# Eight modulation vector blocks of a diffusion-transformer block: which engine sums them, and in which order

## The chip, the cores and the metric

The kernel runs on one core of one Trainium2 chip. The metric is the device time of one execution in microseconds (us). All times below are device times or times from one profiled execution, counted from the first instruction of its span.

## What is computed

One block of a transformer on 512 tokens of 2048 channels, all in 32-bit floats:

```
mod = silu(c) @ w_ada + b_ada             # six vectors of 2048: shift 1, scale 1, gate 1, shift 2, scale 2, gate 2
h   = rmsnorm(x) * g_norm_mix * (1 + scale1) + shift1
x   = x + gate1 * (fft2(h).real @ w_out)  # the Fourier mixing, in 4 channel groups
h2  = rmsnorm(x) * g_norm_ffn * (1 + scale2) + shift2
x   = x + gate2 * (relu(h2 @ w_ffn_in) ** 2 @ w_ffn_out)
out = rmsnorm(x) * g_final
```

The change touches only how scale 2 and shift 2 are computed: two products of a vector of 2048 with a matrix of 2048 x 2048 each, 16 MB each in w_ada.

## The kernel before, in words

Every 32-bit product of matrices is made from a high and a low part in three TensorE (PE) passes (`product`). Weights come in 1 MB loads issued by SyncE (SP) into `raw`, a ring of four slots. SP issues its loads in one written order (`loads`, lines 61 to 76) and, before each, waits until the load four before it in that ring has been used up (`consumed`, line 374). So one late reader holds every load behind it, those of other tiles too.

**Blocks.** Scale 2 and shift 2 are cut into eight blocks v = 0 to 7 of 512 columns (`BLOCKS`, even v scale, odd v shift, two blocks for each group of four channel tiles), and each block into four units (v, q) of 512 rows, one load each. A unit is summed either by PE (`block_rows_sum`, line 1469: 16 small products with `silu32` as the weights, into bank 6) or by VectorE (DVE) (`block_unit`, line 1020: four operations of 128x512, each multiplying by a scalar and adding into `acc_b`). Where a block has units of both kinds, PE adds DVE's partial sum with four more small products after its own last unit (here called the share). Then ScalarE (ACT) copies the row out of the bank (`rows_of_block`, line 541), PE turns it (`turn_block`, line 1493), and DVE adds the bias and the gain (`turned_block`, line 896).

**Stage 1, the mixing (units n = 0 to 15).** For each n, PE makes an even part (16 products and 2 of a short tail) and an odd part (16 products) with the weights `mixw`, which come in a ring of four slots of their own and whose sum and difference DVE makes (`mix_sums`, line 943). A slot of `mixw` is free when unit n - 4 is done. ACT copies the result out, DVE updates x (`update_x`, line 994), ACT squares it, PE turns it back (`turn_back`, line 1500), ACT copies that out (`back_copy`, line 600), and GpSimd (POOL) spills it to memory, 1 MB for each of four groups. From n = 10 on each unit's loads are its mixing weights and then two units of the blocks. `BLOCKS_AT` (line 105) says which units PE sums between the even and the odd part of n; DVE sums (0,0), (1,0) and (2,0) at n = 10, 12 and 14, behind the mixing sums of n + 2.

**Between the stages**, PE sums (3,0) and (3,1), adds up the squares, turns the last tile back and spreads the inverse norm. DVE splits the first weights of the feed-forward (`up_low`, line 1038): the loads up 0 and up 1 hold two slots of `raw` from their landing until up_low(1) and up_low(3).

**Stage 2, the prelude of the feed-forward (steps k = 0 to 15).** For each channel tile k, DVE scales (`h2_scaled`), ACT makes the high part (`h2_high`), DVE the low part (`h2_low`), and PE makes 12 products of 128x512 (`up_step`, line 1571). Ahead of step k, PE sums the units that `LATE_BLOCKS` names and turns the block that `LATE_TURN` names; DVE takes the turned block at the step that `LATE_TURNED_AT` names, ahead of its low part of that k. Tiles 4, 8 and 12 need blocks 2 and 3, 4 and 5, 6 and 7. SP's order of loads here is up 0, up 1, (3,0) to (5,3), up 2, (6,0) to (7,3), up 3, and then those of the feed-forward's first period. POOL loads gate 2's weights from its own queue, 1 MB at a time. After the prelude come 15 periods of the feed-forward and the final norm, about 1,290 us, in which no line is touched.

Of the kernel before, what the change touches and what calls it, by code (L numbers as in the profile page):

```python
# [9 lines left out]
def fourier_ffn_block(nc, x, x_turned, c, w_ada, vectors, bias_rows, g_final, w_mix, w_mix_first, w_ffn_in, w_ffn_out,  # L10
# [40 lines left out]
    MU = DT  # L51
# [1 line left out]
    MIX_BANKS = 3  # L53

    BLOCKS = [(j, b) for b in range(DB) for j in (SCALE2, SHIFT2)]
    ROWS_BY_DVE = [(0,)] * 3 + [()] * 5
    rows_by_pe = lambda v: [q for q in range(UK) if q not in ROWS_BY_DVE[v]]

    units = [("seq",)] + [("ada", SCALE1, k) for k in range(DT)]
# [5 lines left out]
    blocks = [("block", v, q) for v in range(len(BLOCKS)) for q in range(UK)]  # L65
# [4 lines left out]
    for n in range(10, MU):  # L70
# [31 lines left out]
    LAST = U0 + PERIODS * PS  # L102
    GATE1_AT = 8
    UPDATED = {9: (0, 1), 10: (2, 3), 11: (4, 5, 6), 12: (7, 8, 9), 13: (10, 11), 14: (12, 13), 15: (14,)}
    BLOCKS_AT = {10: [(0, 1)], 11: [(0, 2), (0, 3)], 12: [(1, 1)], 13: [(1, 2), (1, 3)], 14: [(2, 1)],
                 15: [(2, 2), (2, 3)]}
    BLOCK_BY_DVE_AT = {0: 10, 1: 12, 2: 14}
    BLOCK_ROWS_AT = {0: 11, 1: 13, 2: 15}
    TURN_BLOCK_AT = {0: 12, 1: 14}
    BLOCK_TURNED_AT = {0: 12, 1: 14}  # L110
    LATE_BLOCKS = {1: [(3, 2), (3, 3)], 2: [(4, 0), (4, 1)], 3: [(4, 2), (4, 3)], 4: [(5, 0), (5, 1)],
                   5: [(5, 2), (5, 3)], 7: [(6, 0), (6, 1)], 8: [(6, 2), (6, 3)], 9: [(7, 0), (7, 1)],
                   10: [(7, 2), (7, 3)]}
    LATE_ROWS_AT = {3: 1, 4: 3, 5: 5, 6: 8, 7: 10}
    LATE_TURN = {3: 3, 4: 5, 5: 6, 6: 10, 7: 11}
    LATE_TURNED_AT = {2: 2, 3: 3, 4: 5, 5: 7, 6: 10, 7: 11}
    UP_LATE_AT = {4: 5, 5: 6, 6: 10, 7: 12}
    pe_order = [("ada", SCALE1, k) for k in range(DT) if k % SHARE == SHARE - 1]
    pe_order += [("ada", SHIFT1, k) for k in range(DT) if k not in SHIFT1_BY_DVE]
# [63 lines left out]
    with ExitStack() as ctx:  # L183
# [305 lines left out]
        def _(act):  # L489
# [51 lines left out]
            def rows_of_block(v):  # L541

                if ROWS_BY_DVE[v]:
                    act.wait_ge(block_sum, v + 1)
                else:
                    act.wait_ge(gemv_pe, pe_order.index(("block", v, rows_by_pe(v)[-1])) + 1)
                act.wait_ge(rows_turned, 4 + max(v - 1, 0))
                nc.scalar.activation(block_rows[:, v % 2, :], banks[:, 6, P * (v % 4):P * (v % 4 + 1)], ACT.Copy)\
                    .then_inc(rows_out, 1)
# [238 lines left out]
        def _(dve):  # L788
# [231 lines left out]
            def block_unit(v, q):  # L1020

                u = position[("block", v, q)]
                acc = acc_b[:, v % 2, :]
                dve.wait_ge(raw_full[u % RAW], filled[u])
                if v >= 2:
                    dve.wait_ge(block_sum, v - 1)
                step = UK * dve_blocks.index(("block", v, q))
                for i in range(UK):
                    k = UK * q + i
                    source = raw[:, u % RAW, COLS * i:COLS * (i + 1)]  # L1030
                    if i == 0 and q == ROWS_BY_DVE[v][0]:
                        nc.vector.tensor_scalar(acc, source, silu[:, k:k + 1], None, ALU.mult).then_inc(block_step, 1)
                    else:
                        dve.wait_ge(block_step, step + i)
                        nc.vector.scalar_tensor_tensor(acc, source, silu[:, k:k + 1], acc,
                                                       ALU.mult, ALU.add).then_inc(block_step, 1)
# [18 lines left out]
            def h2_low(k):  # L1055

                dve.wait_ge(h2_hi, k + 1)
                nc.vector.scalar_tensor_tensor(acts[:, k, 1, :], hmod[:, k % 2, :], mods[:, SHIFT2, k:k + 1],  # L1058
                                               acts[:, k, 0, :].bitcast(F32), ALU.add, ALU.subtract).then_inc(h2_lo, 1)
# [8 lines left out]
            for n in range(MU):  # L1068
                for u in UPDATED.get(n - 1, ()):
                    add_square(u)  # L1070
                for _ in range(2):
                    if gates_left:
                        gemv(GATE1, gates_left.pop(0))
                if n <= GATE1_AT:
                    mix_sums(n + 3)
                elif GATE1_AT + 1 < n < MU - 2:
                    mix_sums(n + 2)
                if n == GATE1_AT + 1:
                    gate_vector()
                for v in range(len(BLOCKS)):  # L1080
                    if BLOCK_BY_DVE_AT.get(v) == n:
                        for q in ROWS_BY_DVE[v]:
                            block_unit(v, q)
                    if BLOCK_TURNED_AT.get(v) == n:
                        turned_block(v)
                for u in UPDATED.get(n, ()):
                    update_x(u)
# [13 lines left out]
            for k in range(DT):  # L1101
                for v in range(len(BLOCKS)):
                    if LATE_TURNED_AT.get(v) == k:
                        turned_block(v)
                if k + 1 < DT:
                    if (k + 1) % GT == 0:
                        dve.wait_ge(mod_step, mods_after(2 * ((k + 1) // GT) + 1))
                    h2_scaled(k + 1)
                h2_low(k)
                for m in range(4, UPS):  # L1110
                    if UP_LATE_AT[m] == k:
                        up_low(m)
# [212 lines left out]
        def _(pe):  # L1325
# [143 lines left out]
            def block_rows_sum(v, q):  # L1469

                u = position[("block", v, q)]
                mine = rows_by_pe(v)
                pe.wait_ge(raw_full[u % RAW], filled[u])
                if q == mine[0]:
                    pe.wait_ge(rows_out, 4 + v)
                for i in range(UK):
                    for a in range(4):
                        mm = nc.tensor.matmul(banks[32 * a:32 * (a + 1), 6, P * (v % 4):P * (v % 4 + 1)],  # L1478
                                              silu32[:, UK * q + i, :],
                                              raw[:, u % RAW, COLS * i + P * a:COLS * i + P * (a + 1)],  # L1480
                                              start=(q == mine[0] and i == 0),
                                              stop=(q == mine[-1] and i == UK - 1 and not ROWS_BY_DVE[v]),
                                              skip_group_check=True)
                mm.then_inc(gemv_pe, 1)
                if q == mine[-1] and ROWS_BY_DVE[v]:
                    pe.wait_ge(block_step, UK * sum(len(ROWS_BY_DVE[i]) for i in range(v + 1)))
                    for a in range(4):
                        mm = nc.tensor.matmul(banks[32 * a:32 * (a + 1), 6, P * (v % 4):P * (v % 4 + 1)],
                                              ones[:, 0:32], acc_b[:, v % 2, P * a:P * (a + 1)],
                                              start=False, stop=True, skip_group_check=True)  # L1490
                    mm.then_inc(block_sum, 1)

            def turn_block(v):

                pe.wait_ge(rows_out, 5 + v)
                pe.wait_ge(mod_step, mods_after(v - 1) - v % 2 if v else MODS_GATE - 1)
                nc.tensor.transpose(banks[:, 7, P * (v % 4):P * (v % 4 + 1)], block_rows[:, v % 2, :], ident[:, :])\
                    .then_inc(rows_turned, 1)
# [30 lines left out]
            for n in range(MU):  # L1529
                turned_now = UPDATED.get(n - 1, ())  # L1530
                pe.wait_ge(w_lo, n + 1)
                if n >= MIX_BANKS:
                    pe.wait_ge(mix_out, n - MIX_BANKS + 1)
                mm = even_part(n, n >= 2)
                if n == GATE1_AT + 1:
                    turn_rows(3, 7)
                for u in turned_now[:1]:
                    turn_back(u)
                for v, q in BLOCKS_AT.get(n, ()):
                    block_rows_sum(v, q)  # L1540
                for v in range(len(BLOCKS)):
                    if TURN_BLOCK_AT.get(v) == n:
                        turn_block(v)
                if n >= 2:
                    mm = odd_part(n, False)
                mm.then_inc(w_used, 1)
                for u in turned_now[1:]:
                    turn_back(u)
                if n == GATE1_AT:
                    pe.wait_ge(gemv_step, SCALE1_STEPS + SHIFT1_STEPS + DT)  # L1550
                    add_share(6, acc_s, True).then_inc(gate_sum, 1)
# [2 lines left out]
            turn_back(MU - 2)  # L1554
            block_rows_sum(3, 1)
            turn_block(2)
            pe.wait_ge(square_added, MU - 3)
            pe.wait_ge(square_made, MU)
            for t in range(TT):
# [180 lines left out]
```

## Time and profile before

| | us |
|---|---|
| three timed executions | 1656.57, 1661.64, 1663.57 |
| their median | 1661.64 |
| the profiled execution's own time | 1659.18 |
| its span, first to last instruction | 1657.3 |
| mean granted TensorE clock, share of full | 0.988 |

The profile is of one execution. Busy times are sums over an engine; "idle before" is the time an engine stood still just before an instruction, with the engine or DMA that ended it. A row of a timeline has start, duration, engine, line, operation, tiles and count, and in brackets such an idle time. A time span over a whole stage contains what several engines do side by side, so only what PE waits for, and what the waits ahead of PE depend on, moves the end.

### The profile page before, as it was taken

To read this page: it belongs to the slowest core of one execution; us is meant where nothing else is said; L and a number is where in the kernel's file an instruction comes from. 1 tells how busy PE (TensorE), PEld (TensorE's weight loads), DVE (VectorE), ACT (ScalarE), POOL (GpSimd) and SP (SyncE) were. 2 spreads that over 40 slices of the span, in tenths; PEclk is the share of its full clock that TensorE was granted. 3 is DMA by queue.
4 is the path that set the end of the run, shared out by engine and by line. 5 is a ranking of instruction groups with operands and counts; after the bars stand their busy time and mean duration, and the time that the engine had idled before them with its cause. 6 is when DMAs were issued, how large, how long until landed. Compare 5 with 4: busy or idle time off the path is not lost.

```text
span 1657.3 us, 20535 instructions
## 1 busy us (share of the span) xinstructions
PE 1591.6 (96%) x8056; PEld 1304.4 (79%) x8056; DVE 1228.7 (74%) x1199; ACT 545.6 (33%) x661; POOL 17.6 (1%) x30
## 2 busy tenths in 40 slices
PE   6899888899999999999999999999999999999997
PEld 4668777678888888888888888888888888888875
DVE  6748675348888888886868686868686867777878
ACT  5410023123232333333333333333333333333342
POOL 0000000000000000000000000000000000000000
PEclk9999999899999999999999999999999999999998
DMA  9999967972525353432323232323232222223252
GB/s 345 367 400 371 405 240 273 365 259 102 203 102 203 106 199 119 161 109 95 118 84 126 76 127 83 119 93 109 101 101 101 101 101 101 101 101 102 102 203 102
DMA packets 103666, 276.69 MB, mean 167 GB/s; under 512 B 4380, under 2 KB 5692, under 8 KB 92220
## 3 DMA queue, kind: packets, MB, share of 16 engines
q1 hardware_dynamic: 99872, 253.85, 42.1%
q0 software_dynamic: 3600, 22.06, 3.7%
q8 instruction: 38, 0.62, 0.2%
q14 instruction: 12, 0.10, 0.0%
q10 hardware_dynamic: 144, 0.07, 0.0%
HBM read 267.57 MB, written 8.39 MB: 167 GB/s over the span
## 4 chain that ended last, share of the span: by engine, by line
PE 89%; DMA 6%; DVE 4%; ACT 1%; issue 0%; SPq 0%; DVEq 0%
PE banks L1328 16%; PE banks L1329 16%; PE banks L1330 16%; PE banks L1627 11%; PE banks L1625 11%; PE banks L1629 11%; DMA mixw<-in_w_mix 3%; DMA raw<-in_w_ada 3%; PE banks L1456 2%; PE banks L1464 2%; PE banks L1478 1%; DMA xres<-in_x 0%; DVE acc_a L840 0%; DVE mixw L947 0%; PE banks L1458 0%
## 5 line engine op out<-in xcount | busy, mean ns | idle before, releaser
L1169 DVE TENSOR_TENSOR stp<-raw,stp 128x1024 fp32r<-128x1024 f32 x330 | 402.2, 1223 | 156.7 <-ACT stp L711 154.1
L711 ACT ACTIVATE stp<-raw 128x1024 fp32r<-128x1024 f32 x330 | 343.2, 1054 | 523.2 <-PE banks L1330 233.0
L1328 PE MATMUL banks<-acts,stp 128*128 128x512 f32 x1024 | 402.2, 393 | 9.6 <-DVE acts L1058 9.6
L1329 PE MATMUL banks<-acts,stp 128*128 128x512 f32 x1024 | 400.6, 391 | 0.0
L1330 PE MATMUL banks<-acts,stp 128*128 128x512 f32 x1024 | 400.6, 391 | 0.0
L1625 PE MATMUL banks<-stp,hid 128*128 128x512 f32 x840 | 326.8, 389 | 0.0
L1629 PE MATMUL banks<-stp,hid 128*128 128x512 f32 x840 | 326.8, 389 | 0.0
L1627 PE MATMUL banks<-stp,hid 128*128 128x512 f32 x840 | 326.8, 389 | 0.0
L1188 DVE TENSOR_TENSOR dacc<-dacc,banks 128x1024 f32<-128x1024 f32 x202 | 245.5, 1215 | 14.2 <-PE banks L1629 14.2
L1328 PEld LDWEIGHTS banks<-acts,stp 128*128 128x128 f32 x1024 | 193.4, 189 | 52.5 <-DVE acts L1058 7.9
L1330 PEld LDWEIGHTS banks<-acts,stp 128*128 128x128 f32 x1024 | 193.5, 189 | 40.6
L1329 PEld LDWEIGHTS banks<-acts,stp 128*128 128x128 f32 x1024 | 193.6, 189 | 39.8
L1625 PEld LDWEIGHTS banks<-stp,hid 128*128 128x128 f32 x840 | 157.6, 188 | 33.0 <-DVE stp L1169 0.2
L1629 PEld LDWEIGHTS banks<-stp,hid 128*128 128x128 f32 x840 | 157.7, 188 | 32.8
L1627 PEld LDWEIGHTS banks<-stp,hid 128*128 128x128 f32 x840 | 157.7, 188 | 32.6
L689 ACT ACTIVATE hid<-hsum 128x512 fp32r<-128x512 f32 x45 | 28.5, 633 | 138.0 <-DVE hsum L1132 93.5
L840 DVE SCALAR_TENSOR_TENSOR acc_s<-raw,silu,acc_s 128x2048 f32<-128x2048 f32 x26 | 61.1, 2349 | 5.6 <-DMA raw<-in_w_ada 4.5
L1120 DVE TENSOR_TENSOR sq<-sq 128x1024 f32<-128x1024 f32 x32 | 37.9, 1222 | 31.3 <-ACT sq L677 31.3
L1456 PE MATMUL banks<-freq,mixw 128*128 128x257 f32 x256 | 59.0, 384 | 1.0 <-DVE f L983 0.9
L689 ACT ACTIVATE hid<-sq 128x512 fp32r<-128x512 f32 x60 | 37.4, 623 | 68.4 <-DVE sq L1129 62.4
L1464 PE MATMUL banks<-freq,mixw 128*128 128x255 f32 x256 | 58.8, 383 | 0.9 <-DVE mixw L950 0.9
L1145 DVE TENSOR_TENSOR raw<-raw 128x1024 f32<-128x1024 f32 x30 | 36.7, 1223 | 29.4 <-DMA raw<-in_w_ffn_out 29.4
(187 smaller groups left out, 1246.2 us busy)
## 6 DMA issues: line engine op xcount, KB each, us to landing
raw<-in_w_ada SPq DMA_DIRECT2D x80, 1024.0 KB, 8.5
raw<-in_w_ffn_in SPq DMA_DIRECT2D x64, 1024.0 KB, 6.5
raw<-in_w_ffn_out SPq DMA_DIRECT2D x64, 1024.0 KB, 5.0
mixw<-in_w_mix SPq DMA_DIRECT2D x16, 1024.0 KB, 12.9
gate_w<-in_w_ada POOLq DMA_DIRECT2D x16, 1024.0 KB, 5.0
xres<-in_x SPq DMA_DIRECT2D x4, 1024.0 KB, 10.4
xt<-in_x_turned SPq DMA_DIRECT2D x4, 1024.0 KB, 16.3
xmix_d<-back POOLq DMA_DIRECT2D x4, 1024.0 KB, 9.9
```

The costliest lines, as they stand in the source:

```text
L689: nc.scalar.activation(hid[:, a, :, 0, :], quarters[a], ACT.Copy).then_inc(h_hi, 1)
L711: nc.scalar.activation(stp[:, slot, 0, :, :], source.rearrange("p (a n) -> p a n", a=2), ACT.Copy).then_inc(w_hi, 1)
L1169: nc.vector.tensor_tensor(stp[:, slot, 1, :, :], source.rearrange("p (a n) -> p a n", a=2), stp[:, slot, 0, :, :].bitcast(F32), ALU.subtra ...
L1188: nc.vector.tensor_tensor(dst, dst, banks[:, b:b + 2, :], ALU.add).then_inc(d_read, 1)
L1328: nc.tensor.matmul(bank, w_hi_ap, m_hi, start=first, stop=False)
L1329: nc.tensor.matmul(bank, w_hi_ap, m_lo, start=False, stop=False)
L1330: return nc.tensor.matmul(bank, w_lo_ap, m_hi, start=False, stop=last)
L1456: nc.tensor.matmul(bank, mixw[n % MIX_SLOTS][:, 0, i, :], freq[:, i, 0:EVEN], start=(first and i == 0), stop=False, skip_group_check=True)
L1464: mm = nc.tensor.matmul(banks[:, n % MIX_BANKS, EVEN:N], mixw[n % MIX_SLOTS][:, 1, i, :], freq[:, i, EVEN:N], start=(first and i == 0), st ...
L1625: nc.tensor.matmul(banks[:, b + tt, :], hid[:, q, kk, 0, tok], stp[:, slot, 0, kk, :], start=(kk == 0 and q not in (2, 3, 6)), stop=False, ...
L1627: nc.tensor.matmul(banks[:, b + tt, :], hid[:, q, kk, 0, tok], stp[:, slot, 1, kk, :], start=False, stop=False, skip_group_check=True)
L1629: mm = nc.tensor.matmul(banks[:, b + tt, :], hid[:, q, kk, 1, tok], stp[:, slot, 0, kk, :], start=False, stop=kk == HALF_T - 1, skip_group ...
```

## The change

The first four blocks are summed on PE alone, in the order of their loads: at n = 10 to 15 one unit between the even and the odd part and one after the odd part, then (3,0), (3,1) and (3,2) after the loop. Of each of the last four blocks, DVE sums q = 0 and 1 and PE q = 2 and 3. DVE's eight units stand in stage 2 behind its low part of k = 0 to 5, 8 and 9 (`LATE_BY_DVE`). The turns and what follows them move to other steps. The calls of `mix_sums`, and the order of the loads, are as before.

```diff
-    ROWS_BY_DVE = [(0,)] * 3 + [()] * 5
+    ROWS_BY_DVE = [()] * 4 + [(0, 1)] * 4
...
-    BLOCKS_AT = {10: [(0, 1)], 11: [(0, 2), (0, 3)], 12: [(1, 1)], 13: [(1, 2), (1, 3)], 14: [(2, 1)],
-                 15: [(2, 2), (2, 3)]}
-    BLOCK_BY_DVE_AT = {0: 10, 1: 12, 2: 14}
+    BLOCKS_AT = {n: blocks[2 * (n - 10):2 * (n - 9)] for n in range(10, MU)}
...
-    LATE_BLOCKS = {1: [(3, 2), (3, 3)], 2: [(4, 0), (4, 1)], 3: [(4, 2), (4, 3)], 4: [(5, 0), (5, 1)],
-                   5: [(5, 2), (5, 3)], 7: [(6, 0), (6, 1)], 8: [(6, 2), (6, 3)], 9: [(7, 0), (7, 1)],
-                   10: [(7, 2), (7, 3)]}
+    LATE_BLOCKS = {1: [(3, 3)], 2: [(4, 2)], 3: [(4, 3)], 4: [(5, 2)], 5: [(5, 3)], 7: [(6, 2)], 8: [(6, 3)], 9: [(7, 2)],
+                   10: [(7, 3)]}
+    LATE_BY_DVE = {0: (4, 0), 1: (4, 1), 2: (5, 0), 3: (5, 1), 4: (6, 0), 5: (6, 1), 8: (7, 0), 9: (7, 1)}
     LATE_ROWS_AT = {3: 1, 4: 3, 5: 5, 6: 8, 7: 10}
-    LATE_TURN = {3: 3, 4: 5, 5: 6, 6: 10, 7: 11}
-    LATE_TURNED_AT = {2: 2, 3: 3, 4: 5, 5: 7, 6: 10, 7: 11}
+    LATE_TURN = {3: 2, 4: 4, 5: 6, 6: 9, 7: 11}
+    LATE_TURNED_AT = {2: 1, 3: 2, 4: 5, 5: 7, 6: 9, 7: 11}
...
                 if ROWS_BY_DVE[v]:
-                    act.wait_ge(block_sum, v + 1)
+                    act.wait_ge(block_sum, v - 3)
...
                 dve.wait_ge(raw_full[u % RAW], filled[u])
-                if v >= 2:
-                    dve.wait_ge(block_sum, v - 1)
+                if q == 0 and v >= 6:
+                    dve.wait_ge(block_sum, v - 5)
...
                 for v in range(len(BLOCKS)):
-                    if BLOCK_BY_DVE_AT.get(v) == n:
-                        for q in ROWS_BY_DVE[v]:
-                            block_unit(v, q)
                     if BLOCK_TURNED_AT.get(v) == n:
                         turned_block(v)
...
                 h2_low(k)
+                if k in LATE_BY_DVE:
+                    block_unit(*LATE_BY_DVE[k])
...
-                for v, q in BLOCKS_AT.get(n, ()):
+                for kind, v, q in BLOCKS_AT.get(n, ())[:1]:
                     block_rows_sum(v, q)
...
                 mm.then_inc(w_used, 1)
+                for kind, v, q in BLOCKS_AT.get(n, ())[1:]:
+                    block_rows_sum(v, q)
...
             block_rows_sum(3, 1)
             turn_block(2)
+            block_rows_sum(3, 2)
```

## Rows read from the trace of the kernel before

**Rows 1.** The page: the span, and the chain that ended last.

```profile
span 1657.3 us, 20535 instructions
...
PE 89%; DMA 6%; DVE 4%; ACT 1%; issue 0%; SPq 0%; DVEq 0%
```

**Rows 2.** Busy time in two stretches: stage 1 from n = 10, stage 2.

```profile
205.00:274.40 69.40, 63.26 (x575) 53.74 (x573) 52.81 (x86) 21.58 (x38) 2.35 (x3) 0.98 0.72 268
...
291.60:357.40 65.80, 56.52 (x713) 43.47 (x713) 20.19 (x34) 11.57 (x20) 2.92 (x3) 0.91 0.99 361
```

**Rows 3.** What SP's queue waited for, 205 to 358 us (total, times, longest).

```profile
SPq L391 <- DVE acc_b L1035: 53.6, 3, 20.1
```

**Rows 4.** Timeline of PE, n = 10 to the squares (start, duration).

```profile
209.42 1.08 PE L1478 MATMUL banks<-raw,silu 128*32 128x128 f32 x32
210.43 3.71 PE L1464 MATMUL banks<-freq,mixw 128*128 128x255 f32 x16
...
220.62 0.40 PE L1488 MATMUL banks<-acc_b,ones 128*32 128x128 f32 x8
...
247.81 4.27 PE L1464 MATMUL banks<-freq,mixw 128*128 128x255 f32 x16
...
273.78 0.60 PE L1506 MATMUL banks<-ident,xnew 128*128 128x128 f32 x4
277.79 1.08 PE L1478 MATMUL banks<-raw,silu 128*32 128x128 f32 x32 [3.41 <-DMA raw<-in_w_ada]
...
281.68 0.28 PE L1561 MATMUL banks<-ones,square_sum 128*128 128x1 f32 x2
```

**Rows 5.** Timeline of SP's issues; then PE's waits for DVE's update, 205 to 358 us.

```profile
215.98 1.25 SPq L391 DMA_DIRECT2D raw<-in_w_ada  x2
...
PE banks L1506 <- DVE xnew L1007: 6.1, 3, 3.6
```

**Rows 6.** Timeline of DVE: its unit (0,0), the operation behind it, and a mixing sum.

```profile
213.11 0.48 DVE L1032 TENSOR_SCALAR acc_b<-raw,silu 128x512 f32<-128x512 f32 x1
213.63 2.33 DVE L1035 SCALAR_TENSOR_TENSOR acc_b<-raw,silu,acc_b 128x512 f32<-128x512 f32 x3
215.87 0.75 DVE L1000 SCALAR_TENSOR_TENSOR half_new<-xnew,mods,xt 128x512 f32<-128x512 f32 x1
...
236.91 1.23 DVE L947 TENSOR_TENSOR mixw<-mixw 128x1024 f32<-128x1024 f32 x1 [1.29 <-DMA mixw<-in_w_mix]
```

**Rows 7.** Busy DMA: a stretch of stage 2, with the rate at its end.

```profile
290.00:318.00 28.00, 22.36 (x249) 16.73 (x253) 7.38 (x13) 4.57 (x8) 2.92 (x3) 0.82 1.04 382
```

**Rows 8.** SP's loads of w_ada, 289 to 345 us: time to landing.

```profile
DMA to landing us min/median/max: 5.0/8.4/13.7
```

**Rows 9.** Timeline of DVE: up_low(3), up_low(5); the group of all its low parts.

```profile
288.04 1.23 DVE L1042 TENSOR_TENSOR stp<-raw,stp 128x1024 fp32r<-128x1024 f32 x1 [1.19 <-ACT stp L618]
...
328.92 1.22 DVE L1042 TENSOR_TENSOR stp<-raw,stp 128x1024 fp32r<-128x1024 f32 x1
...
L1058 DVE SCALAR_TENSOR_TENSOR acts<-hmod,mods,acts 128x512 fp32r<-128x512 f32 x16 | 12.0, 747 | 12.7 <-ACT acts L625 12.4
```

**Rows 10.** Timeline of PE in stage 2: the unit (4,1), steps 2, 5 and 11, the first period.

```profile
304.82 1.08 PE L1478 MATMUL banks<-raw,silu 128*32 128x128 f32 x32 [1.98 <-DMA raw<-in_w_ada]
305.83 0.50 PE L1328 MATMUL banks<-acts,stp 128*128 128x512 f32 x1
...
326.61 0.50 PE L1328 MATMUL banks<-acts,stp 128*128 128x512 f32 x1 [1.78 <-DVE acts L1058]
...
357.42 0.50 PE L1328 MATMUL banks<-acts,stp 128*128 128x512 f32 x1 [1.70 <-DVE acts L1058]
...
376.59 0.39 PE L1625 MATMUL banks<-stp,hid 128*128 128x512 f32 x1
```

**Rows 11.** Two stretches behind such waits, with the clock.

```profile
314.00:317.00 3.00, 3.00 (x8) 2.32 (x8) 0.71 (x2) 0.72 (x1) 0.00 (x0) 0.50 1.06 388
...
327.50:331.00 3.50, 3.50 (x10) 2.69 (x9) 2.64 (x4) 0.82 (x2) 0.00 (x0) 0.51 1.03 375
```

## The prediction

> **What bounds the kernel now.** I read the chain of waits first, then the time windows, then the queue of SP, then the timelines. 89% of the chain that ended last is PE [rows 1], so time is won only where PE waits, works or runs at its lower clock. The change touches only 205 to 358 us; what follows is moved as a whole. In stage 1 from n = 10, PE is busy 63.3 of 69.4 us, in stage 2 56.5 of 65.8 us, at 0.91 of its clock, and there the DMA engines are busy 99% [rows 2]. The reader is to see that these are two different stages: PE bound with a slack DMA (0.72), and DMA and PE side by side.
>
> SP's queue says where the DMA's slack comes from: 53.6 us in three waits for DVE's units (0,0), (1,0), (2,0) [rows 3]. Unit (0,0) starts on DVE at 213.11, when the mixing sum ahead of it is done, the operation behind it at 215.87 (2.8 us for a unit), and SP issues at 215.98 [rows 5, 6]. Two of the loads held behind it are mixing weights: those of n = 14 are summed at 236.91, after a wait for their load [rows 6]. The updates of x stand behind that sum on DVE, and three times, 6.1 us in all, PE waits for an update [rows 5]. One clock fall follows: an odd part takes 4.27 us at 247.81 where it takes 3.71 at 210.43 [rows 4].
>
> **Stage 1, part by part.** Removed: DVE's three units, 3 x 2.8 us ahead of the updates, and three shares on PE, some 0.33 us each (220.62, 0.40 us with its tail [rows 4]). Added on PE: three units. A unit takes 1.0 us (209.42 to 210.43 [rows 4]). Moved: at n = 10, 12 and 14 the first unit now frees its slot when PE comes to it, between the even and the odd part, about 210.4 for (0,0) against 215.98: 5.6 us earlier. SP then issues the second load only after the odd part, but that was waiting too. So the weights of n = 13 and 14 land some 3 us or more before their old times, and nothing in the order of DVE stands before the updates but sums whose data are there. I take all 6.1 us of PE's waits as gone, and the clock loss with them: 0.6 us from the row above, as much again for the units ahead of it, 1.2. (Bounds: nothing of the 6.1, if the loads stay late; all, plus 1 us more of clock. I take the upper end, since the release is 5.6 us earlier and the longest of these waits is 3.6.) The last odd part ends at 273.78 now [rows 4]. Then: 273.8 - 6.1 - 1.2 + 2.0 (two of the three added units; (2,3) moves behind the odd part, and so does not count) - 1.0 (shares) = 267.5.
>
> **Between the stages.** Now PE waits 3.41 us for unit (3,0), which it starts at 277.79, about 1 us more for (3,1), and starts the squares at 281.68 [rows 4]. After the change (2,3) is done at 268.5, and only then SP may issue (3,1); (3,2) follows it, since up_low(1) has long run. A load that finds the DMA empty lands 5.0 us after its issue [rows 8]; at 382 GB/s 1 MB (1,049 KB) takes 2.74 us [rows 7], so 2.3 us are the lead. (3,1) lands at 273.5, (3,2) at 276.3, and with its 1.0 us the squares start at 277.3: **4.4 us earlier**. What is late next is thus a landing: of 8 us won, half goes back. Everything up to the end of up_low(3), 289.27 [rows 9], hangs on the squares and moves by the same 4.4. Call that end U, and count stage 2 from it: now step 2 starts at U + 16.6, step 5 at U + 37.3, step 11 at U + 68.2 [rows 10]. From step 11 on the order is as before (19.2 us to the first period, for seven steps of 2.74 us [rows 10]; DVE's eight units are over by then).
>
> **Stage 2.** PE loses nine of its 18 units here and gains four shares. DVE gains eight units of 2.8 us, each of which first waits for its own landing, with the low part of the next step queued behind it, and PE behind that. Up 1 frees its slot only at U, so the loads (3,3), (4,0), (4,1), (4,2) leave together. On the DMA are also POOL's last spill and its first load for gate 2. Six transfers from U + 0.5: (4,2) lands at U + 16.9. The same count of five gives U + 14.2 for (4,1) before the change, and PE took it up at 304.82, U + 15.6 [rows 10]; so I add half of that misfit, U + 17.6. That the spill and the gate come in between is read from this misfit. The Trainium skill, "DMA: Bandwidth & Descriptors", section "Queues, rings and completion order", says that each DMA engine goes round between the queues that have work, packet by packet; by a strict order of issue the gate load would stand behind (4,2), and step 2 and the sum would be 2.7 us earlier.
>
> Block 3 must be turned before step 2 now (step 3 before), behind (4,2) on PE. From landing to step: 1.0 for the unit, 0.2 for the turn, 1.7 until DVE has scaled and made its low part [rows 10], 2.9. **Step 2 at U + 20.5**. Unit (5,0), two transfers behind (4,2), lands at U + 23.1, DVE has it done at U + 25.9 and the low part of k = 3 at U + 27.3: step 3 there, though PE is free at U + 24.6 (20.5 + 2.74 + 1.0 + 0.33). In series behind (4,2) come (4,3), four units of block 5, up 2 and (6,0): 7 x 2.74, U + 36.8. DVE waits for (6,0) behind the low part of k = 4: 2.8 for the unit, 1.7 for block 4's turn, a scaling and a low part of 0.75 each [rows 9]. **Step 5 at U + 41.3**, 4 us later than now. Then on DVE the unit (6,1) 2.8, up_low(4) 1.2, a scaling and low part 1.4, up_low(5) 1.2: U + 47.9, where up_low(5) now ends at U + 40.9 [rows 9]. Only this frees up 2's slot, and SP has nothing to do until then. Then (6,3), (7,0), (7,1), (7,2): 2.3 + 4 x 2.74, U + 61.2. Step 9 is 2.9 later, U + 64.1, step 10 at + 2.74 + 1.33, U + 68.2, step 11 at + 2.74 + 0.2 + 1.7, **U + 72.8**: 4.6 later than now.
>
> The clock: behind two of PE's waits of 1.7 to 1.8 us it is at 0.50, that is 1.2 GHz, for 3 and 3.5 us [rows 11], some 1.5 us of loss each; both are already in the present 68.2. The new waits (steps 5 and 9, some 4 and 3 us) are longer. I take 2.0 us more on the path, between 0 (hidden, since after a fall PE only catches up with a landing) and 4.5 (three falls). So stage 2 is 6.6 us longer.
>
> **Sum:** - 4.4 + 6.6 = + 2.2 us. Against the profiled execution's own 1659.18 that is 1661.4. The median shown is 2.5 above that execution; the four known times have a mean of 1660.2, and with that as base I forecast 1662.5, **no change that can be told**. About 0.5%, 8.3 us, is what a measurement of this kernel can tell from none. The mixing sums, which the change's few words name, are not touched by the diff: zero.
>
> **Rivals.**
> 1. *Stage 2 stays as long as now.* DVE is busy only 20.2 of 65.8 us there [rows 2], so its units could be covered. Then only - 4.4 is left: 1654.8. Against: DVE is in order, and waits for landings count though they are no work. Still within 0.5%.
> 2. *PE sets stage 2.* Nine units fewer at 0.95 and four shares more: - 7.2, with - 4.4 gives - 11.6, 1647.6, faster by over 0.5%. For it: PE busy 86% there. Against: DMA busy 99%, with the same loads to bring, and SP held by up 2.
> 3. *The ring locks, slower by over 0.5%.* Place: a slot is freed by a DVE unit that itself waits for a landing. One round is 5.0 for a load alone, 2.8 for the unit, 1.4 for the low part, 9.2 us for two units that PE takes as they come, in 5.5. If the rounds of (5,0)/(5,1), (6,0)/(6,1) and (7,0)/(7,1) don't overlap, that is 3 x 3.7 = 11 more: 1672.5. It decides if SP issues (6,0) after up 2 has landed, so that the DMA stands idle. For it: 53.6 us of SP's waits are of this kind now. Against: DVE is done with (5,1) at U + 30.1, so SP can issue (6,0) then, and up 2 lands only at U + 34.0 (17.6 + 6 x 2.74).
> 4. *Stage 1 wins nothing,* since the loads are late for another reason: + 6.6, 1665.8, the same.
>
> **How the numbers follow.** My forecast 0.45, rival 1 0.15, rival 2 0.15, rival 3 0.20, rival 4 0.05. Faster 0.15, same 0.65, slower 0.20. The range reaches from between rivals 1 and 2, 1652, to just short of rival 3, 1671.
>
> **What would show it.** Stage 1: SP's three long waits for DVE gone, no wait of PE for the update, last odd part at about 267.5, squares at about 277.3 behind waits for (3,1) and (3,2). Stage 2: DVE waiting for w_ada's loads in several places, PE waiting some 4 us ahead of step 5 and 3 us for (7,2), the DMA idle for some us before (6,3) is issued, step 11 about 73 to 75 us after up_low(3), at about 358 to 360. Wrong would be: step 11 before 352 (rivals 1 and 2) or after 366 (rival 3), or PE's waits of stage 1 still there.

## The result, and the profile after

Six timed executions took 1667.79 to 1671.06 us, median 1669.1, beside 1661.79 before (six executions). The ratio is 1.0046 with a 95% interval of 1.0028 to 1.0063, so 5 to 10 us slower, and on a second occasion 1.0057 (1.0044 to 1.0071), median 1670.0. Both intervals leave out 1: the change makes the kernel slower, by about half a per cent. The forecast was 1662.5, in a range from 1652 to 1671. The profiled execution took 1668.52 us, its span is 1666.4, 9.1 more than before.

To compare the two traces I count from fixed points. T is PE's first turn back after n = 10's even part, U the end of up_low(3), as in the prediction. The last column is a second profile of the changed kernel, from the run that repeats it further down.

| us | before | changed | changed, second profile |
|---|---|---|---|
| T, from the start | 208.9 | 212.8 | 209.2 |
| T to the end of the last odd part | 64.9 | 59.1 | 59.1 |
| T to the first square sum | 72.8 | 69.1 | 70.2 |
| first square sum to U | 7.6 | 6.5 | 9.1 |
| U to step 1 / 2 / 5 | 9.5 / 16.6 / 37.3 | 13.7 / 21.0 / 42.0 | 13.5 / 21.8 / 43.8 |
| U to step 9 / 11 | 56.3 / 68.2 | 67.4 / 78.3 | 69.4 / 80.2 |

Of the 9.1 us, 3.9 lie ahead of T, where no instruction differs; the second profile has T at 209.2, so that part is variation. The rest is stage 1 won and stage 2 lost: from T to U 4.8 us less and in stage 2 10.2 more in the first profile, 1.1 less and 12.1 more in the second. The two differ from T to U mainly in the square sums. The rows of the first profile, first what SP and PE waited for from 205 to 368 us (total, times, longest), against [rows 3, 5]:

```profile
SPq L389 <- PE banks L1475: 88.3, 20, 13.3
SPq L389 <- DVE acc_b L1033: 27.6, 6, 10.8
...
PE banks L1325 <- DVE acts L1056: 21.1, 7, 5.5
PE banks L1475 <- DMA raw<-in_w_ada: 8.1, 3, 4.7
```

PE's waits for an update of x (6.1 us before) are gone. In their place come 21.1 us of waits for h2's low part, nearly all of them in stage 2. The windows of stage 2, of two stretches in it with an idle DMA (its busy share is the number before the last), and of the square sums in the two profiles:

```profile
290.70:366.70 76.00, 52.67 (x457) 39.04 (x457) 42.16 (x66) 12.09 (x20) 2.92 (x3) 0.84 0.85 309
330.00:336.00 6.00, 5.63 (x14) 4.17 (x15) 5.89 (x9) 2.08 (x3) 0.00 (x0) 0.51 0.05 18
356.00:360.00 4.00, 4.00 (x10) 3.14 (x11) 3.89 (x6) 1.06 (x1) 0.00 (x0) 0.52 0.03 9
...
281.90:288.40 6.50, 5.75 (x40) 5.05 (x36) 2.25 (x5) 1.75 (x3) 0.76 (x1) 0.72 0.08 31
```

```profile
279.40:288.50 9.10, 8.32 (x40) 7.62 (x36) 2.28 (x5) 1.75 (x3) 0.76 (x1) 0.50 0.06 21
```

Before, the DMA was busy 99% of stage 2 and PE 56.5 of 65.8 us [rows 2]. Now both are idler, 85% and 52.7 of 76.0 us, at a clock of 0.84: PE got less work and more waiting. How DVE's units stand in the timeline of the changed kernel, and PE beside them:

```profile
297.64 0.49 DVE L1030 TENSOR_SCALAR acc_b<-raw,silu 128x512 f32<-128x512 f32 x1 [7.03 <-DMA raw<-in_w_ada]
298.16 2.33 DVE L1033 SCALAR_TENSOR_TENSOR acc_b<-raw,silu,acc_b 128x512 f32<-128x512 f32 x3
...
325.87 0.49 DVE L1030 TENSOR_SCALAR acc_b<-raw,silu 128x512 f32<-128x512 f32 x1 [5.32 <-DMA raw<-in_w_ada]
...
335.71 1.22 DVE L1040 TENSOR_TENSOR stp<-raw,stp 128x1024 fp32r<-128x1024 f32 x1
```

```profile
302.14 0.79 PE L1325 MATMUL banks<-acts,stp 128*128 128x512 f32 x1 [5.42 <-DVE acts L1056]
...
306.51 1.08 PE L1475 MATMUL banks<-raw,silu 128*32 128x128 f32 x32
307.52 0.33 PE L1494 MATMUL banks<-ident,block_rows 128*128 128x128 f32 x1
309.43 0.50 PE L1325 MATMUL banks<-acts,stp 128*128 128x512 f32 x1 [1.58 <-DVE acts L1056]
...
330.37 0.80 PE L1325 MATMUL banks<-acts,stp 128*128 128x512 f32 x1 [5.48 <-DVE acts L1056]
...
351.74 1.93 PE L1475 MATMUL banks<-raw,silu 128*32 128x128 f32 x32 [4.72 <-DMA raw<-in_w_ada]
353.61 0.48 PE L1494 MATMUL banks<-ident,block_rows 128*128 128x128 f32 x1
355.86 0.79 PE L1325 MATMUL banks<-acts,stp 128*128 128x512 f32 x1 [1.78 <-DVE acts L1056]
```

The reader is to see three places: step 1 behind DVE's unit (4,0), which waits 7.03 us for its load; step 5 behind (6,0), which waits 5.32; and step 9 behind (7,2), whose load stands in SP's order behind that of (6,3), and this one could go out only when up_low(5) (335.71) had freed up 2's slot (SP's wait for it is 11.8 us, its longest from 300 to 340 us). Behind each wait the products are at half clock (0.79 and 0.80 us for the first one, where it is 0.50 at 309.43).

### The profile page after: what moved, and what is told of

Same layout as the page of the kernel before. It is cut to its first block, busy times and chain, and to the rows that moved or that the text cites. A ratio compares the mean times of both kernels' runs of the same rounds, so it can differ in the third digit from the quotient of the medians.

```text
span 1666.4 us, 20256 instructions
## 1 busy us (share of the span) xinstructions
PE 1591.8 (96%) x7904; PEld 1302.1 (78%) x7904; DVE 1242.6 (75%) x1219; ACT 546.4 (33%) x661; POOL 17.6 (1%) x30
## 4 chain that ended last, share of the span: by engine, by line
PE 88%; DMA 6%; DVE 4%; issue 1%; ACT 0%; SPq 0%; DVEq 0%
PE banks L1325 16%; PE banks L1326 16%; PE banks L1327 16%; PE banks L1627 11%; PE banks L1625 11%; PE banks L1629 11%; DMA raw<-in_w_ada 3%; DMA mixw<-in_w_mix 3%; PE banks L1461 2%; PE banks L1453 2%; DVE acc_s L838 1%; PE banks L1475 1%; PE banks L1342 1%; DVE acc_b L1033 1%; DVE mixw L945 0%
## 5 line engine op out<-in xcount | busy, mean ns | idle before, releaser
L1325 PE MATMUL banks<-acts,stp 128*128 128x512 f32 x1024 | 403.2, 394 | 21.1 <-DVE acts L1056 21.1
L687 ACT ACTIVATE hid<-sq 128x512 fp32r<-128x512 f32 x60 | 37.4, 623 | 68.2 <-DVE sq L1126 62.4
## 6 DMA issues: line engine op xcount, KB each, us to landing
xres<-in_x SPq DMA_DIRECT2D x4, 1024.0 KB, 10.2
```

The lines of the kernel that those rows point to most:

```text
L1325: nc.tensor.matmul(bank, w_hi_ap, m_hi, start=first, stop=False)
```

## The experiments

The differences are against the changed kernel unless said otherwise. All ratios are to the kernel before, run on the same chip. Theory A is that stage 1 wins and DVE's units in stage 2 cost more, by waiting in order for their landings.

**Stage 1 alone.**

```diff
-    ROWS_BY_DVE = [()] * 4 + [(0, 1)] * 4
+    ROWS_BY_DVE = [()] * 8
-    LATE_BY_DVE = {0: (4, 0), 1: (4, 1), 2: (5, 0), 3: (5, 1), 4: (6, 0), 5: (6, 1), 8: (7, 0), 9: (7, 1)}
+    LATE_BY_DVE = {}
...
+    LATE_BLOCKS, LATE_TURN, LATE_TURNED_AT as before, but for (3, 2)
```

> Only the first half of the change: blocks 0 to 3 on PE in the order of the loads, (3,2) ahead of the squares; the last four blocks on PE alone, with the turns where they stood before. Theory A (stage 1 wins, DVE's units in stage 2 cost more): from n = 10 to the end of up_low(3) about 79.5 us as in the changed kernel (84.3 before), stage 2 about 68 us as before, 1657 us in all, 4 to 5 faster than before. Rival B (the new order on PE is no gain, the cost of the changed kernel is in stage 1 or ahead of it): 1661 or more.

Measured: 0.9981 (0.9972 to 0.9990), 3.2 us faster. T to U 75.5 us where it is 80.4 before, stage 2 69.9 us. Theory A holds, since the interval leaves out 1, and B falls; the gain is somewhat smaller than the 4 to 5 expected. The 75.5 us are not typical: with the same stage 1, the first profile of the changed kernel has 75.6, and nine others have 78.8 to 79.4, mostly because in them the square sums run at half clock throughout (9.1 us to U, not 6.5). The kernel before has one profile only (80.4), and the run of stage 2 alone, with the old stage 1, has 79.5. So what stage 1 wins is less certain than stage 2's loss.

**Stage 2 alone** (against the kernel before).

```diff
-    ROWS_BY_DVE = [(0,)] * 3 + [()] * 5
+    ROWS_BY_DVE = [(0,)] * 3 + [()] + [(0, 1)] * 4
+    LATE_BLOCKS (with (3, 2) at k = 1), LATE_BY_DVE, LATE_TURN, LATE_TURNED_AT of the changed kernel
```

> Only the second half: DVE sums (0,0), (1,0), (2,0) in stage 1 as before, and the last four blocks are split between DVE and PE as in the changed kernel. Theory A: up_low(3) to step 11 about 78 us, where it is 68 before and 78.3 after; 1671 to 1673 in all, slower than the changed kernel by what stage 1 won. Rival B: no slower than the changed kernel, 1665 to 1669.

Measured: 1.0038 (1.0025 to 1.0051), 6.3 us slower; U to step 11 78.0 us, as expected. PE's waits from 285 to 370 us:

```profile
PE banks L1330 <- DVE acts L1058: 19.3, 7, 5.0
PE banks L1480 <- DMA raw<-in_w_ada: 4.2, 1, 4.2
```

The mechanism is where theory A has it. Its total of 1671 to 1673 was missed: 1668.85 lies in rival B's range, which had been no slower than the changed kernel. The two halves give - 3.2 + 6.3 = + 3.1, less than the 7.6 and 9.5 of both together; how much of this gap is a joint cost and how much the intervals (1.5 to 3 us to either side) stays open. The clock of the square sums may be a part of it: from them to U it took 6.4 us at 0.71 of the clock in this profile, and 9.1 at 0.50 in the changed kernel's second one (above). No run shows that it is.

**The work of DVE's units, or their waits.**

```diff
                 for i in range(UK):
                     k = UK * q + i
-                    source = raw[:, u % RAW, COLS * i:COLS * (i + 1)]
+                    wide = COLS if i == 0 else 8
+                    source, acc = raw[:, u % RAW, COLS * i:COLS * i + wide], acc_b[:, v % 2, 0:wide]
```

> The changed kernel with three of the four operations of each of DVE's units cut to 8 columns, so that a unit takes about 1.0 us in place of 2.8 and still waits for its load; most of DVE's part of scale 2 and shift 2 is left out. If DVE's wait for the landing, with the next low part behind it, is what costs (theory A): PE still waits ahead of steps 1 and 5, and (7,2) still lands late, about 1.8 us is won at each of three places, 1663 to 1665. If DVE's work costs (rival C): nearly all of stage 2's 10 us comes back, 1658 to 1659.

This kernel leaves out most of DVE's part of the sums. Measured: 1.0031 (1.0020 to 1.0041), median 1667.09, which is outside both forecasts (1663 to 1665, and 1658 to 1659). In the trace the first unit shrinks from 2.8 to 1.2 us, and DVE's wait for it is as long:

```profile
297.47 0.49 DVE L1031 TENSOR_SCALAR acc_b<-raw,silu 128x512 f32<-128x512 f32 x1 [7.04 <-DMA raw<-in_w_ada]
297.99 0.75 DVE L1034 SCALAR_TENSOR_TENSOR acc_b<-raw,silu,acc_b 128x8 f32<-128x8 f32 x3
298.66 0.15 DVE L900 TENSOR_TENSOR mods<-banks,vec_t 128x4 f32<-128x4 f32 x1
```

Some 13 us less work on DVE (8 x 1.6) gives back 2 to 4 us of 7.6 and 9.5; stage 2 still takes 74.6 us, 6.5 more than before, step 1 starts at U + 12.2, step 9 at U + 64.1. The larger part of the cost is thus the wait and not the work, and rival C falls. In stage 2 of the profiles the work is still worth 3.7 to 5.6 us of 10.2 to 12.1.

**The place of (6,0) and (6,1).**

```diff
-    LATE_BY_DVE = {0: (4, 0), 1: (4, 1), 2: (5, 0), 3: (5, 1), 4: (6, 0), 5: (6, 1), 8: (7, 0), 9: (7, 1)}
+    LATE_BY_DVE = {0: (4, 0), 1: (4, 1), 2: (5, 0), 3: (5, 1), 5: (6, 0), 6: (6, 1), 8: (7, 0), 9: (7, 1)}
...
                 h2_low(k)
-                if k in LATE_BY_DVE:
-                    block_unit(*LATE_BY_DVE[k])
                 for m in range(4, UPS):
                     if UP_LATE_AT[m] == k:
                         up_low(m)
+                if k in LATE_BY_DVE:
+                    block_unit(*LATE_BY_DVE[k])
```

> The changed kernel with DVE's units (6,0) and (6,1) a step later, at k = 5 and 6, and every unit of DVE behind up_low of its step, so that neither the low part of k = 5 nor up_low(4) stands behind the landing of (6,0). Theory A (what costs is DVE's wait in order, and through up_low(5) the slot of up 2, behind which the DMA engines were 5% busy from 330 to 336 us): up_low(5) ends about 43 us after up_low(3) in place of 48.5, step 5 at about 37 in place of 42, (7,2) and step 9 about 5 earlier, stage 2 about 73 to 74 in place of 78.3, 1664 in all. Rival F (the loads come no faster): step 9 stays at 67, 1668 to 1669.

Measured: 1.0014 (1.0004 to 1.0025), median 1663.9. Step 5 at U + 36.4, step 9 at U + 62.2, step 11 at U + 73.6: within 1 us of what theory A gave (up_low(5) ends at U + 44.5, 1.5 later than that). up_low(4) now stands ahead of the unit's wait, and up_low(5) starts at 331.74:

```profile
323.98 1.22 DVE L1040 TENSOR_TENSOR stp<-raw,stp 128x1024 fp32r<-128x1024 f32 x1 [1.61 <-ACT stp L616]
327.66 0.48 DVE L1030 TENSOR_SCALAR acc_b<-raw,silu 128x512 f32<-128x512 f32 x1 [2.46 <-DMA raw<-in_w_ada]
...
331.74 1.22 DVE L1040 TENSOR_TENSOR stp<-raw,stp 128x1024 fp32r<-128x1024 f32 x1
```

Two units a step later, and every unit behind up_low of its step, give back 5 to 7 us of the loss (1.0014 against 1.0046 and 1.0057). Rival F falls: the loads come sooner once up 2's slot is free.

**The clock.**

```diff
                     if first:
+                        if k in (1, 5, 9):
+                            for _ in range(20):
+                                nc.tensor.matmul(banks[:, 5, :], acts[:, 0, 0, 0:P], acts[:, 0, 0, :], start=True, stop=True)
                         for v, q in LATE_BLOCKS.get(k, ()):
```

> The changed kernel with 20 products of 128x512 into a bank that nobody reads, ahead of the units of steps 1, 5 and 9, where PE waits 4 to 7 us; they add nothing to the output. They keep PE busy for 4.5 us each at 2.4 GHz, within the wait. If the clock's fall to 1.2 GHz behind these waits is on the path (theory C), the products of steps 1, 5 and 9 run at full clock, 1.8 + 2.4 + 1.9 us and about 1 for the unit at step 9 are won: stage 2 in 72 to 74, 1663 to 1664. If PE only meets the next landing sooner (rival): steps 2, 6 and 10 start where they do now, 1668 to 1670.

Measured: 1.0021 (1.0011 to 1.0031), median 1665.83, so 4 to 6 us faster than the changed kernel by ratios from three occasions, whose intervals touch in the one case (1.0028 to 1.0063) and are apart in the other (1.0044 to 1.0071). The same three stretches of this kernel and of the changed one's second profile (the clock is the third number from the end):

```profile
302.00:306.00 4.00, 2.96 (x12) 2.11 (x12) 3.01 (x4) 0.55 (x1) 0.00 (x0) 1.00 1.05 389
330.00:336.00 6.00, 3.13 (x13) 2.31 (x13) 5.89 (x9) 1.68 (x2) 0.00 (x0) 1.00 0.51 176
352.00:360.00 8.00, 6.22 (x49) 4.64 (x48) 4.54 (x9) 1.78 (x2) 0.00 (x0) 0.82 0.49 179
```

```profile
302.00:306.00 4.00, 4.00 (x10) 3.14 (x11) 3.01 (x4) 0.00 (x0) 0.00 (x0) 0.50 1.05 390
330.00:336.00 6.00, 3.75 (x9) 2.98 (x10) 5.86 (x10) 1.67 (x2) 0.00 (x0) 0.50 0.21 78
352.00:360.00 8.00, 4.47 (x38) 3.30 (x39) 3.76 (x7) 1.72 (x2) 0.00 (x0) 0.50 0.61 225
```

The products are useless, and still the kernel is faster, so by the timed executions the clock's fall is on the path, as theory C has it, though 1665.83 lies between its 1663 to 1664 and the rival's 1668 to 1670. The profile doesn't show the sum. Stage 2 takes 79.2 us in it, where 72 to 74 were expected and the changed kernel has 78.3 and 80.2. That execution took 1669.06, 3.2 above the median of its kernel, and its steps 2, 6 and 9 began at half clock, which costs there what was won at 1 and 5. At step 9 the filler products end only 16.1 us after up_low(5); without them PE took (7,2) 14.8 and 14.9 us after it. So this filler was too long for its wait, by a little over 1 us.

**POOL's load for gate 2.**

```diff
             for k in range(DT):
-                if k >= 1:
+                if k == 0:
+                    pool.wait_ge(w_used, MU + 5)
+                else:
                     pool.wait_ge(gemv_step, BEFORE_GATE2 + k)
```

> The changed kernel with POOL's first load of gate 2's weights held back until step 9 is done, so that it doesn't share the DMA engines with (4,1) and (4,2). Theory G (loads of two queues share, each 1 MB costs those beside it 2.74 us): step 2 at 18.3 us after up_low(3) in place of 21.0, step 5 at 39.3 in place of 42.0, 2.7 less in all, 1666. Rival (a load from POOL's queue only fills what SP's leaves free): step 2 at 21, 1668 to 1669.

Measured: 1.0054 (1.0038 to 1.0070), no gain. Step 2 at U + 22.0. DVE goes from the low part of k = 1 into (4,1) with no wait, where it waited 0.8 us, but step 2 stands behind step 1, whose products run at half clock, and they behind the wait for (4,0), which lands at U + 9.1 here and at U + 9.2 with the gate load:

```profile
303.28 0.80 PE L1327 MATMUL banks<-acts,stp 128*128 128x512 f32 x1 [5.71 <-DVE acts L1058]
308.70 1.20 PE L1477 MATMUL banks<-raw,silu 128*32 128x128 f32 x32
```

There is no DMA wait ahead of the unit (4,2) at 308.70. So the forecast's chain to step 2 was not the one that ruled.

**The changed kernel again.**

> The changed kernel once more, beside the others on the same chip: 1669. The time until n = 10, which was 3.9 us later in its profile than before, where no instruction differs, is 209 to 212 us in this profile if that is variation from run to run, and 212.8 again if the change causes it.

Measured: 1.0057 (1.0044 to 1.0071), T at 209.2. Over the twelve profiles of changed kernels and the one of before, T lies between 208.8 and 212.8, with the same instructions ahead of it.

**All late blocks on PE, each taken a step after its turn.**

```diff
     (against the kernel with stage 1 alone)
-    LATE_TURN = {3: 3, 4: 5, 5: 6, 6: 10, 7: 11}
-    LATE_TURNED_AT = {2: 2, 3: 3, 4: 5, 5: 7, 6: 10, 7: 11}
+    LATE_TURN = {3: 2, 4: 4, 5: 6, 6: 9, 7: 11}
+    LATE_TURNED_AT = {2: 1, 3: 3, 4: 5, 5: 7, 6: 10, 7: 11}
```

> The first half of the change as in the run above, and in stage 2 each turned block is taken by DVE a step after PE's turn (turns at steps 2, 4, 6, 9, 11, taken at 3, 5, 7, 10, 11), so that PE no longer waits 1.7 us for DVE at steps 3, 5 and 10. Theory D (these waits and the clock falls behind two of them are on the path): 5 us from the waits and up to 3 from the clock, stage 2 in 60 to 63 us, 1649 to 1652 in all. Rival E (the DMA is busy 99%, so PE only meets its loads later): stage 2 in 66 to 68, 1655 to 1657.

Measured: 0.9964 (0.9951 to 0.9976), 1657.3, stage 2 64.2 us. Some 3 us beyond stage 1 alone, less than theory D's 5 and more. Stage 2 lies between the two theories (60 to 63, 66 to 68), the total at the upper edge of rival E's 1655 to 1657. PE now waits for (4,1) instead, 3.5 us:

```profile
305.49 1.15 PE L1476 MATMUL banks<-raw,silu 128*32 128x128 f32 x32 [3.49 <-DMA raw<-in_w_ada]
```

**The same, with the gate load held back.**

> The first half of the change, the last four blocks on PE alone, each turned block taken a step after its turn, and gate 2's first load held back until step 9 is done. If both theories D and G hold, step 2 comes 2.7 us earlier than without the last part, and the kernel takes 1654 to 1655, 7 to 8 less than before. If step 2's loads aren't on its path, 1657 as without it.

Measured: 0.9951 (0.9938 to 0.9964), 1652.2, stage 2 61.0 us. Step 2 at U + 13.4 where it was 16.9, 3.5 earlier for a transfer of 2.74. PE goes through both units without a wait:

```profile
301.58 1.95 PE L1478 MATMUL banks<-raw,silu 128*32 128x128 f32 x64
```

Here the landing of (4,1) is on the path, and a load of the other queue, issued behind it, did delay it. The Trainium skill, "DMA: Bandwidth & Descriptors", section "Queues, rings and completion order", says that each DMA engine goes round between its queues packet by packet. This pair of runs agrees, by the 3.5 us. The intervals of the two ratios overlap (0.9951 to 0.9976 without the hold), so for the total the 2 us between them are not shown.

> The kernel with the first half of the change, the last four blocks on PE alone, each turned block taken a step after its turn, and gate 2's first load held back, once more, beside the two above on the same chip: 1652, stage 2 in 61 us. If it was luck of that chip, 1655 to 1657.

Measured: 0.9942 (0.9923 to 0.9960), 1652.3, stage 2 62.1. It beats both kernels, on two chips, and step 2 comes at U + 13.0. In stage 2 the DMA is now busy all the time, so what is left there is the loads. The first profile of this kernel (the run ahead of this one), from the start of step 0 to step 11:

```profile
292.50:351.20 58.70, 52.39 (x682) 40.05 (x682) 20.09 (x33) 11.25 (x20) 2.93 (x3) 0.96 1.04 381
```

**The split with its units at later steps**, the turns and the gate as in those two.

```diff
-    LATE_BY_DVE = {0: (4, 0), 1: (4, 1), 2: (5, 0), 3: (5, 1), 4: (6, 0), 5: (6, 1), 8: (7, 0), 9: (7, 1)}
+    LATE_BY_DVE = {1: (4, 0), 2: (4, 1), 3: (5, 0), 4: (5, 1), 5: (6, 0), 6: (6, 1), 8: (7, 0), 9: (7, 1)}
```

> The changed kernel with every one of DVE's units of blocks 4 to 6 a step later and behind up_low of its step, each turned block taken a step after its turn, and gate 2's first load held back until step 9 is done: DVE's share of the work is as in the changed kernel, its place is not. If the place is all that costs (theory A), nothing of the split is left on the path and PE has some 7 us less to do in stage 2 than in the kernel with all late blocks on PE: stage 2 in 56 to 60 us, 1648 to 1651. If the round through the ring of four slots costs as such, since a slot that DVE frees is freed later than one that PE frees (theory H): stage 2 longer than the 61.0 of that kernel, 64 to 70, 1655 to 1660.

Measured: 0.9952 (0.9936 to 0.9967), 1655.2, stage 2 65.9 us. With the place mended the split loses almost all of its cost by the ratios, but nothing is gained over PE alone (0.9951 and 0.9942), though PE has some 6 us less to do by the count of its units (8 x 0.94 less 4 x 0.33). Stage 2 is 4 to 5 us longer than there. Both numbers lie where theory H has them (64 to 70, 1655 to 1660), not where theory A has them (56 to 60, 1648 to 1651): the place isn't all that costs. But this profile is of an execution 2.9 us above its kernel's median, and the ratios of the whole don't tell split and PE alone apart, so the size of what is left stays open.

## Why the prediction was right or wrong

It forecast no change that can be told, + 2.2 us on the path. The measured 7.6 (and 9.5) is in the range and on the edge of half a per cent, but the intervals leave out 1: the kernel is slower, which the forecast had not called. The terms beside the two profiles:

| us | forecast | first profile | second profile |
|---|---|---|---|
| T to U | - 4.4 | - 4.8 | - 1.1 |
| U to step 11 | + 6.6 | + 10.2 | + 12.1 |
| sum | + 2.2 | + 5.4 | + 11.0 |

The structure held; stage 2 was much too small, and stage 1's gain was met in one profile of the two.

**Stage 1, right up to the squares.** SP's long waits for DVE and PE's for the updates went. The last odd part was to end 58.6 us after T (267.5 - 208.9), and ended after 59.1. The squares were to be 4.4 earlier: 3.7 and 2.6, behind waits for (3,1) and (3,2), which were named as what is late next. That U moves by the same as the squares was wrong by 1.1 us one way and 1.5 the other, since the square sums' own clock varies (7.6 us to U before, 6.5 and 9.1 after).

**Stage 2, right in kind, too small.** + 6.6 was forecast, + 10.2 and + 12.1 came. Step 2 was given at U + 20.5 and came at 21.0, *for another reason*, which is luck: I took it from the landing of (4,2). The trace has no wait there, and holding the gate load back moved nothing. Step 1 waits for DVE, which waits for (4,0) (U + 8.7 by my own count of transfers, 9.2 measured), and its products then run at half clock. I had passed over step 1. Step 5 (41.3; measured 42.0, in the second profile 43.8) and up_low(5) (47.9; 48.5 and 50.3) came by the chain as written, and the move of (6,0) and (6,1) showed it by experiment. From there the sum fell behind in the first profile: (7,2) landed at 63.3 in place of 61.2, step 9 came at 67.4 in place of 64.1, step 11 at 78.3 in place of 72.8 + 2.0.

**Two terms of stage 2 were mis-sized.** One is the clock. I allowed 2.0 us, since I thought that PE would only meet the next landing sooner. The filler products gave 4 to 6 us back in timed executions. At step 9 the profile shows it: (7,2) takes 1.93 us, not 1.08, and step 9's products last from 355.86 to 360.65, 4.8 us in place of 2.95 at full clock (309.43 to 312.38, up to the next unit), with no landing behind them that would hide it: some 3 us on the path at this one place. The other is the landing of (7,2), 2.1 us late, of which 0.6 had been lost before. The sum counts four transfers behind up_low(5), 13.3 us with the lead; PE took (7,2) up 14.8 us after it, and by then the DMA had moved 5.1 MB, nearly five. Which load shared the DMA with it no run settles. In the second profile step 5 already came 2.5 us late.

**Rivals.** Rival 1 (DVE covers its units) and rival 2 (PE sets stage 2) fell: less work on PE gave nothing, even in the last experiment. Of rival 3, the mechanism (a slot freed by an engine that itself waits) is there through up 2's slot, with the DMA 5% busy for 6 us. There is a second idle stretch, 3% busy from 356 to 360, when SP waits for DVE's (7,1) to free its slot; it holds loads of the feed-forward only, and from step 11 to the first period it is 19.2 us as before. So it is one place on the path, not three. Rival 4 fell with the run of stage 1 alone.

## What to carry to other kernels

Work given to an idle engine that runs in order costs its waits for data besides the work, and here the waits were the larger part: put it behind everything that the bound engine needs next, and behind everything that frees a slot of the ring. Taking a moved unit off the bound engine gives nothing where the loads set the pace; count the transfers in flight first, those of other queues too. Price the clock behind every new wait that nothing hides. Give a result that is turned on one engine and taken on another a step between the two, before looking for work to move.

## What had not been expected of the hardware

- Twenty useless products of 128x512 in each of three waits of 4 to 7 us made the kernel 4 to 6 us faster in timed executions. In the profile the granted clock is 1.00 against 0.50 behind two of the three waits.
- The same instructions ahead of T ended between 208.8 and 212.8 us in thirteen profiles, and the square sums took 6.4 to 9.1 us to U with the clock between 0.72 and 0.50. A difference of 4 us between the spans of two single profiles of this kernel means nothing by itself.
- A load of another queue, issued 6 us behind two loads, moved what waited for the second of them by 3.5 us (3.9 in a repeat), more than its own 2.74.
